# Both down projections: five of 22 k-tile pairs by Strassen's seven products, residual added from PSUM

### Which function is being tuned?

```python
def _swiglu(h, w_gate, w_up, w_down):
    return (jax.nn.silu(h @ w_gate) * (h @ w_up)) @ w_down
...
        x = x + _swiglu(_rmsnorm(x, ffn_norm[i]), ffn_w_gate[i], ffn_w_up[i], ffn_w_down[i])
```

### What was edited?

In each of the two down projections a unit now covers 1024 output columns with 44 slots (22 k-tile pairs), two units per layer. The pairs 4, 8, 12, 16 and 20 use seven products. The mixed forms of the hidden activations are made once per layer, in slots 4, 8, 12, 18 and 26 of unit 0, into the free half of `xs`, on VectorE and ScalarE. Plain banks are added to `res` straight from PSUM, the banks of the mixed products after they are summed. The steps that take banks out of PSUM are changed in the gate and up units too: `take_mixed` has four additions, `take_gate` and `take_up` one of two banks each. Of the residual after the first layer, two column blocks are handled during unit 1 and two during the convolution.

```diff
+        whole_hidden = total[:, 0:2, :]
+        mixed_hidden = total[:, 2:4, :].rearrange("p a (b t) -> p (a b) t", b=2)
+        sh = xs[:, KT // 2:, :].rearrange("p k (b t) -> p (k b) t", b=2)
 ...
-        EVICTS = 8
-        EVICT_NO = {P6: 1, P7: 2, P2: 4, P4: 5, P5: 6, P3: 7, P8: 8}
+        EVICTS = 6
+        EVICT_NO = {P6: 1, P7: 2, P5: 4, P2: 5, P4: 5, P3: 6, P8: 6}
+        DN_PAIRS = (4, 8, 12, 16, 20)
 ...
+            def hidden_mixed(kp, s, form):
+                if form == 3:
+                    return half(hs, 2 * kp, 1)
+                return sh[:, 3 * s + form, 0:P], sh[:, 3 * s + form, P:TOK]
 ...
-            def mixed_pair(n, kp, units, bank_free):
-                s = MIXED_PAIRS.index(kp)
-                first, last = s == 0, s == len(MIXED_PAIRS) - 1
+            def mixed_pair(n, kp, mixed_pairs, count, operand, mixed_operand, bank_free):
 ...
-                product(P3, x_mixed(s, 2), *half_slot(u, 1), False, False)
-                product(P5, x_mixed(s, 0), *half_slot(u, 0), first, last).then_inc(slot_used, 1)
-                pe.wait_ge(t_ready, 2 * units + s + 1)
-                product(P6, x_mixed(s, 1), t_hi[:, 1, :], t_lo[:, 1, :], first, last)
-                product(P4, x_half(k2, 1), t_hi[:, 2, :], t_lo[:, 2, :], False, False)
-                product(P7, x_mixed(s, 3), t_hi[:, 0, :], t_lo[:, 0, :], first, last).then_inc(t_used, 1)
+                product(P3, mixed_operand(kp, s, 2), *half_slot(u, 1), False, False)
+                product(P5, mixed_operand(kp, s, 0), *half_slot(u, 0), first, last).then_inc(slot_used, 1)
+                pe.wait_ge(t_ready, count + s + 1)
+                product(P6, mixed_operand(kp, s, 1), t_hi[:, 1, :], t_lo[:, 1, :], first, last)
+                product(P4, half(operand, k2, 1), t_hi[:, 2, :], t_lo[:, 2, :], False, False)
+                product(P7, mixed_operand(kp, s, 3), t_hi[:, 0, :], t_lo[:, 0, :], first, last).then_inc(t_used, 1)
 ...
+            def down(layer, first):
+                blocks = BLOCKS * (layer + 1)
+                for u in range(2):
+                    n = first + FT * u
+                    unit = LAYER_UNITS * layer + BLOCKS + u
+                    def bank_free(bank):
+                        evicted_of(unit - 1, bank)
+                        if bank in (P6, P7):
+                            if u == 0:
+                                pe.wait_ge(hidden_ready, blocks)
+                            elif layer == 0:
+                                pe.wait_ge(xs_ready, 10)
+                    if u == 0:
+                        pe.wait_ge(hidden_ready, blocks - 1)
+                    for kp in range(FT // 2):
+                        if kp in DN_PAIRS:
+                            if u == 0:
+                                pe.wait_ge(mixed_hidden_ready, DN_MIXED * layer + DN_PAIRS.index(kp) + 1)
+                            mixed_pair(n, kp, DN_PAIRS, LAYER_MIXED * layer + BLOCKS * FFN_MIXED + DN_MIXED * u, hs,
+                                       hidden_mixed, bank_free)
+                        else:
+                            plain_pair(n, kp, FT // 2, hs, bank_free,
+                                       (lambda: turn_hidden(blocks - 1)) if u == 0 and kp == 1 else None,
+                                       half_made if u and layer and kp == FT // 2 - 1 else None)
+                        if layer == 0 and u and kp < 2:
+                            turn_res(2, kp)
 ...
+            def hidden_forms_high(layer, s):
+                act.wait_ge(slot_used, S_DN1 if layer else S_DN0)
+                act.wait_ge(hidden_step, 4 * (DN_MIXED * layer + s) + 4)
+                nc.scalar.activation(sh[:, 3 * s:3 * s + 3, 0:P], mixed_hidden[:, 0:3, :],
+                                     ACT.Copy).then_inc(mixed_hidden_hi, 1)
+                nc.scalar.activation(hs[:, 2 * DN_PAIRS[s], P:TOK], mixed_hidden[:, 3, :],
+                                     ACT.Copy).then_inc(mixed_hidden_hi, 1)
+            FORM_SLOTS = (4, 8, 12, 18, 26)
 ...
+                forms = {at: [lambda s=s: hidden_forms_high(layer, s)] for s, at in enumerate(FORM_SLOTS)}
+                unit_slots(first, FT, DN_PAIRS, count(0), merged(before, forms))
+                unit_slots(first + FT, FT, DN_PAIRS, count(1),
+                           merged({0: [take(0)]}, {} if layer else two_norm_steps(0)))
+                if layer == 0:
+                    return merged({0: [take(1)]}, two_norm_steps(2), {9: [lambda: take_root(2)]})
+                take(1)()
 ...
-            def take_mixed(units):
-                dve.wait_ge(t_used, 2 * units + 2)
-                dve.wait_ge(p1_taken, units + 1)
-                at = EVICTS * units
+            def take_mixed(unit, count):
+                dve.wait_ge(t_used, count)
+                dve.wait_ge(p1_taken, unit + 1)
+                at = EVICTS * unit
                 add_in(act_rows[:, 0, :], P6, gate_rows[:, 0, :], at + 1)
-                add_in(act_rows[:, 1, :], P7, act_rows[:, 0, :], at + 2)
-                add_in(act_rows[:, 0, :], P5, act_rows[:, 0, :], at + 3)
-            def take_gate(units, n):
+                add_in(gate_rows[:, 1, :], P7, act_rows[:, 0, :], at + 2)
+                add_in(act_rows[:, 1, :], P5, gate_rows[:, 1, :], at + 3)
+                add_in(act_rows[:, 0, :], P5, act_rows[:, 0, :], at + 4)
+            def take_gate(unit, n):
 
                 dve.wait_ge(slot_used, n + KT - 1)
-                at = EVICTS * units
-                add_in(gate_rows[:, 0, :], P2, gate_rows[:, 0, :], at + 4)
-                add_in(gate_rows[:, 1, :], P4, act_rows[:, 1, :], at + 5)
-                add_in(act_rows[:, 1, :], P5, act_rows[:, 1, :], at + 6)
-            def take_up(units, n):
+                tt(gate_rows, gate_rows, ps[:, P2:P4 + 1, :], ALU.add).then_inc(evicted, 1)
+            def take_up(unit, n):
 
                 dve.wait_ge(slot_used, n + KT)
-                at = EVICTS * units
-                add_in(act_rows[:, 0, :], P3, act_rows[:, 0, :], at + 7)
-                add_in(act_rows[:, 1, :], P8, act_rows[:, 1, :], at + 8)
+                tt(act_rows, act_rows, ps[:, P3:P8 + 1, :], ALU.add).then_inc(evicted, 1)
+                dve.wait_ge(evicted, EVICTS * unit + 6)
 ...
+            def unit_slots(first, slots, mixed_pairs, count, steps, per_loop=0, i=0, ahead=None, after_sums=None):
+                for j in range(slots):
+                    s = mixed_pairs.index(j // 2) if j // 2 in mixed_pairs else None
+                    if s is not None and j % 2 == 0:
+                        if s == 0 and ahead is not None:
+                            ahead()
+                        mix_weights(first, i, j, count + s)
+                        if s == 0 and after_sums is not None:
+                            after_sums()
+                    split(first, 1, per_loop, i, j)
+                    if s is not None and j % 2:
+                        mixed_low(count + s)
+                    for step in steps.get(j, ()):
+                        step()
 ...
+            def mix_hidden(layer, s):
+                done = DN_MIXED * layer + s
+                k1 = 2 * DN_PAIRS[s]
+                dve.wait_ge(hid_turned, BLOCKS * (layer + 1))
+                if done:
+                    dve.wait_ge(mixed_hidden_ready, done)
+                tt(whole_hidden, f32(hs[:, k1:k1 + 2, 0:TOK]), f32(hs[:, k1:k1 + 2, TOK:]), ALU.add).then_inc(whole_made, 1)
+                dve.wait_ge(whole_made, done + 1)
+                a11, a21 = (whole_hidden[:, 0, a * P:(a + 1) * P] for a in range(2))
+                a12, a22 = (whole_hidden[:, 1, a * P:(a + 1) * P] for a in range(2))
+                tt(mixed_hidden[:, 0, :], a21, a22, ALU.add).then_inc(hidden_step, 1)
+                dve.wait_ge(hidden_step, 4 * done + 1)
+                tt(mixed_hidden[:, 1, :], mixed_hidden[:, 0, :], a11, ALU.subtract).then_inc(hidden_step, 1)
+                dve.wait_ge(hidden_step, 4 * done + 2)
+                tt(mixed_hidden[:, 2, :], a12, mixed_hidden[:, 1, :], ALU.subtract).then_inc(hidden_step, 1)
+                tt(mixed_hidden[:, 3, :], a11, a21, ALU.subtract).then_inc(hidden_step, 1)
+            def mixed_hidden_low(layer, s):
+                k1 = 2 * DN_PAIRS[s]
+                dve.wait_ge(mixed_hidden_hi, 2 * (DN_MIXED * layer + s) + 2)
+                tt(sh[:, 3 * s:3 * s + 3, P:TOK], mixed_hidden[:, 0:3, :], f32(sh[:, 3 * s:3 * s + 3, 0:P]), ALU.subtract)
+                tt(hs[:, k1, TOK + P:], mixed_hidden[:, 3, :], f32(hs[:, k1, P:TOK]),
+                   ALU.subtract).then_inc(mixed_hidden_ready, 1)
+            FORM_SLOTS = (4, 8, 12, 18, 26)
 ...
+                def add_last(u):
+                    unit = LAYER_UNITS * layer + BLOCKS + u
+                    for side, b in enumerate((P2, P3)):
+                        dve.wait_ge(slot_used, first + FT * (u + 1) - 1 + side)
```

(201 more changed lines are left out.)

87 lines of the change are left out of this document (37 added, 50 removed).

### What does the profiler show before the change?

One profiled execution on the slowest core, in us unless ns is written; L12 is line 12 of the kernel. 1 busy time (PEld: TensorE's weight loads), 2 busy tenths in 40 slices (PEclk: granted clock), 3 DMA queues, 4 the chain that ended last, 5 costly groups with the idle time before them and its releaser, 6 DMA issues.

```text
span 2147.0 us, 28335 instructions
## 1 busy us (share of the span) xinstructions
PE 2133.2 (99%) x9894; PEld 1772.7 (83%) x9894; DVE 1462.1 (68%) x1608; ACT 1110.3 (52%) x1241; POOL 15.4 (1%) x14
## 2 busy tenths in 40 slices
PE   8999999999999999999999999999999999999999
PEld 7888878888888888888888888888888888888887
DVE  5887756888888886444455555568888888864443
ACT  5466555555556554444444444555555555543332
POOL 0001000000000000000000000000000000000000
PEclk9999999999999999999999999999999999999999
DMA  7554456666666665666666666656666666666665
GB/s 225 157 142 143 136 167 186 202 189 195 199 192 195 195 195 189 193 187 196 190 188 191 187 187 189 188 182 196 196 193 193 198 197 187 195 195 194 191 193 166
DMA packets 234758, 401.55 MB, mean 187 GB/s; under 512 B 15040, under 2 KB 56128, under 8 KB 234688
## 3 DMA queue, kind: packets, MB, share of 16 engines
q1 hardware_dynamic: 233824, 399.30, 60.7%
q10 hardware_dynamic: 864, 1.30, 0.2%
HBM read 398.45 MB, written 2.10 MB: 187 GB/s over the span
## 4 chain that ended last, share of the span: by engine, by line
PE 98%; DVE 1%; ACT 0%; issue 0%; DMA 0%; SPq 0%; ACTq 0%; DVEq 0%
PE ps L695 14%; PE ps L697 14%; PE ps L696 14%; PE ps L470 14%; PE ps L472 14%; PE ps L471 14%; PE ps L441 6%; PE ps L446 3%; PE ps L504 2%; PE ps L623 0%; PE ps L561 0%; PE ps L632 0%; PE ps L613 0%; DMA res<-in_x 0%; DVE w_lo L1196 0%
## 5 line engine op out<-in xcount | busy, mean ns | idle before, releaser
L873 ACT ACTIVATE w_hi<-stage 128x1024 fp32r<-128x1024 f32 x748 | 791.3, 1060 | 949.3 <-PE ps L472 504.6
L1196 DVE TENSOR_TENSOR w_lo<-stage,w_hi 128x1024 fp32r<-128x1024 f32 x748 | 908.3, 1223 | 541.9 <-ACT w_hi L873 531.1
L695 PE MATMUL ps<-w_hi,xs 128*128 128x512 f32 x1144 | 447.2, 391 | 0.0
L697 PE MATMUL ps<-w_hi,xs 128*128 128x512 f32 x1144 | 445.3, 389 | 0.0
L696 PE MATMUL ps<-w_lo,xs 128*128 128x512 f32 x1144 | 445.2, 389 | 0.0
L470 PE MATMUL ps<-w_hi,hs 128*128 128x512 f32 x960 | 375.6, 391 | 0.3
L472 PE MATMUL ps<-w_hi,hs 128*128 128x512 f32 x960 | 373.7, 389 | 0.0
L471 PE MATMUL ps<-w_lo,hs 128*128 128x512 f32 x960 | 373.5, 389 | 0.0
L697 PEld LDWEIGHTS ps<-w_hi,xs 128*128 128x128 f32 x1144 | 214.8, 188 | 44.9
L696 PEld LDWEIGHTS ps<-w_lo,xs 128*128 128x128 f32 x1144 | 214.9, 188 | 44.2
L695 PEld LDWEIGHTS ps<-w_hi,xs 128*128 128x128 f32 x1144 | 214.8, 188 | 44.2
(11 more groups left out here) (175 smaller groups left out, 1691.2 us busy)
## 6 DMA issues: line engine op xcount, KB each, us to landing
stage<-in_w_gate SPq DMA_DIRECT2D x176, 512.0 KB, 3.8
stage<-in_w_up SPq DMA_DIRECT2D x176, 512.0 KB, 4.3
stage<-in_w_down SPq DMA_DIRECT2D x176, 512.0 KB, 3.7
stage<-in_conv_w_in SPq DMA_DIRECT2D x96, 512.0 KB, 3.9
stage<-in_attn_w_in SPq DMA_DIRECT2D x48, 512.0 KB, 3.8
stage<-in_attn_w_out SPq DMA_DIRECT2D x32, 512.0 KB, 4.1
stage<-in_conv_w_out SPq DMA_DIRECT2D x32, 512.0 KB, 3.7
stage<-in_attn_w_in SPq DMA_DIRECT2D x32, 256.0 KB, 3.2
```

Source lines behind the costliest of these rows:

```text
L695: pe.matmul(ps[:, bank, :], hi, b_hi, start=start, stop=False)
L697: return pe.matmul(ps[:, bank, :], lo, b_hi, start=False, stop=stop)
L873: nc.scalar.activation(w_hi[:, j % RING, :], stage[:, j % RING, :], ACT.Copy).then_inc(hi_done, 1)
L1196: tt(w_lo[:, p, :], stage[:, p, :], f32(w_hi[:, p, :]), ALU.subtract).then_inc(lo_done, 1)
```

### What were the times without the change?

| What | Value |
|---|---|
| Time, median of 3 runs | 2148.8 us (2147.83 to 2149.49) |
| The profiled execution's own time | 2148.96 us |
| Its span | 2147.0 us |
| TensorE (PE) busy | 2133.2 us, 99% |
| VectorE (DVE) busy | 1462.1 us, 68% |
| ScalarE (ACT) busy | 1110.3 us, 52% |
| Chain of waits that ended last | PE 98%, DVE 1% |
| PE, longest wait for another engine or a transfer | 5.9 us, for the input `x` |
| ACT w_hi<-stage, 128x1024 | 748 times, mean 1060 ns |
| DVE w_lo<-stage,w_hi, 128x1024 | 748 times, mean 1223 ns |
| `w_down` transfers, 512 KB | 176, median 3.7 us to landing |

### What did the forecast say?

TensorE, busy 99% of the span, was taken to bound the kernel. 2148.8 - 13.6 (matmuls) + 3.6 (unit ends) + 8 (hidden forms) gave about 2147 us, between 2136 and 2154 in 8 of 10 cases.

### Faster or slower?

New time over old: 1.0026, so close to no change.

The kernel became slower: 2154.13 us median of 14 runs (2152.32 to 2154.73) against 2147.91 us (2147.55 to 2149.49), ratio 1.0026 with a 95% interval of 1.0018 to 1.0034. The profiled execution has a span of 2152.8 us, 5.8 us more than before.

A forecast was written before the change was run, and what follows sets the result against it.

The forecast's parts named there:

- The saving: Down projections: one product, three matmuls of 0.227 us, dropped in each of 20 pairs, 13.6 us off the path setting the end.
- Unit ends: Fourth mixed addition and two-bank eviction free the first plain bank some 0.15 us late at about 24 ends: +3.6 us.
- The hour of the eviction: At a unit's end, first plain bank freed at about 1773.5 instead of 1772.29; TensorE wants it at 1773.36.
- The mixing of hidden forms: Unit 0, hidden transposes to slot 9's split: VectorE's path 19.4 us, TensorE there in 15; 4 us per layer, +8.
- The slower case: Forms in slots 8 and 18, in or behind mixed pairs, cost 7 us per layer, unit ends 0.3 us each: 2156 us.
- both stalls gone: No loss at the unit ends nor from the hidden forms in unit 0: 2136 us.

### Why was the prediction wrong?

The forecast was no measurable change, about 2147 us with a range of 2136 to 2154: 13.6 us of matmuls saved, 3.6 us lost at unit ends, 8 us lost to the mixing of the hidden activations. Measured were 2154.13 us for 2147.91, a loss of 0.26%.

- **The main cause.** Two orders of work on VectorE and ScalarE make TensorE lose more than the change saves: the mixed form of the hidden activations made between the two slots of the first mixed pair, and the first two plain banks taken out of PSUM by one addition. With the mixed hidden forms moved out of the mixed pairs the kernel took 2144.91 us, with the first two plain banks freed one by one 2145.57 us, with both 2137.05 us: 17.1 us lay in these two. Neither is a cost of Strassen's products.
- **The steps that failed.** The sum had the unit ends at 3.6 us, and they cost 8.1; it had no term for the end of the kernel, which cost 2.5; and it had the mixing at 8 us without the clock, and it cost 9.3. That is 8.3 us more than the sum had, where it forecast a gain of 2; the largest part, 4.5 us, is the unit ends.
- **The saving: right.** 60 matmuls times 0.227 us is 13.6 us. With both orders undone each down projection was 6.5 us shorter, of 6.8 expected.
- **Unit ends: mechanism right, size wrong.** The prediction had the first plain bank come 0.15 us late at 24 unit ends. Twenty gate/up units lost 0.30 us each in the first layer and 0.40 in the second, 7.0 us; the other four ends lost about 0.26 us each. The hour of the eviction was right: in the end looked at, it was over 0.19 us behind the point where TensorE's next matmul was due (1777.21 against 1776.79 + 0.23). But the restart costs as much again: the weight load waited, and two matmul steps were drawn out, to 0.48 and 0.34 us for 0.23 each. When the bank was freed by its own 128x512 addition, a unit took 43.20 us again, with the fourth addition still ahead of it: of the 1.07 us by which the bank used to be early, that addition takes 0.72, and the 0.35 us left are less than the 0.53 by which the wide one comes later.
- **The mixing of hidden forms: place right, wait near, clock missing.** The prediction counted 4 us per layer up to the split of slot 9, the second of the first mixed pair. TensorE's wait there was 2.67 us. With the unit ends mended, moving the forms as well made unit 0 of the down projection 3.5 us shorter in either layer (120.99 to 117.52 in layer 0), at the full clock in both; that is the price of the wait with all around it. In the profiled execution of the change the clock came on top: behind the wait the granted clock was 0.66 and 0.70 over 5 us, with matmuls 0.42 us apart. Its unit 0 was 4.9 us longer in layer 0 than with the forms moved (122.67 for 117.78) and 4.4 us in layer 1 (122.14 for 117.76), so the lower clock cost about 1.4 and 0.9 us.
- **The slower case.** It feared 2156 us, with the form in slot 18 as a second place of waiting. The trace has just one wait for `w_lo` per layer, at slot 9, and 4.9 and 4.4 us per layer for the 7 feared. Its 0.3 us per unit end was near what was lost (8.1 us over 24), so 2156 came near by one of its two terms. At the other end of the range, 2148.8 - 13.6 is 2135.2 us and not the 2136 that the prediction gave for both stalls gone.
- **The end: left out.** The prediction gave the end of the kernel no term. Between the start of the last matmul and the end it is 6.1 us for 3.6. VectorE has four mixed additions and five others to do from the last mixed pair on, 7.7 us without a gap, and two column blocks of `res` instead of one are stored at the end. No run undid this; it is read from the two traces, and the 2.5 us stayed in every variant.

The sum by what was measured: 13.1 saved in the two down projections, 8.1 lost at unit ends, 9.3 to the mixed forms with the clock, 2.5 at the end, and 1.0 us less ahead of the first unit's end, where nothing was changed (that mark lies at 387.10 us with both edits and at 388.12 with the eviction alone mended, so it differs from one execution to another): +5.8 us, for the 5.8 us between the spans.

### What carries over to other kernels?

When a change removes work from the engine that bounds the kernel, first reckon for each buffer it reuses when the other engines give it back; on a tight hand-over, one wide eviction of two banks can be worse than two narrow ones, although its total is shorter (1.21 us for 1.28 here, and 43.5 to 43.6 us per unit for 43.20). Put extra work for a helper engine midway between the stretches that already load it, and not between two steps that hand over to another engine: ScalarE, which took its steps in the order written, stood idle for 4.5 us here with the next slot ready. Waits shorter than a matmul's recorded duration don't show in the waits view; look at the distance between starts, or at the period of a loop.

### What was not expected of the hardware?

A wait of 2.67 us was followed by a stretch at the lower clock in the profiled execution of the change, in both layers, and by none in the profiled execution in which only the unit ends were mended, with waits of 2.67 and 2.66 us. So the wait alone does not decide it. Nor is it shown to hang on the kernel: over the 14 executions of the change the mean granted clock runs from 0.997 to 0.999, and over the ten with the unit ends mended as well, where the two at 0.997 took longest (2146.24 and 2146.42 us). What decides was not settled. The Trainium skill (TensorE: Matmul & The Clock Gate, "What's actually happening") says that the gate follows how busy TensorE has been recently; no run here tests it.
